# A two-block transformer kernel on Trainium2: one of four weight sums per pair moves from GpSimd to an adding transfer

## Chip, cores and metric

One Trainium2 chip, one core. The metric is the device time of one execution in microseconds (us). Engines: PE is TensorE (matmuls), PEld its weight loads, DVE is VectorE, ACT is ScalarE, POOL is GpSimd, SP is SyncE, which here only issues transfers.

## What is computed

Two blocks on 512 tokens of width 1024, all in float32: an S5 state-space mixer with a gated output, forgetting attention, then a hybrid layer of differential attention, a short convolution and memory attention. Between them stand three MLPs of hidden width 4096, and it is their second matmul that the change touches:

```python
def sqrelu_mlp(h, w1, w2):
    a = jnp.square(jax.nn.relu(h @ w1))
    return a @ w2
```

## The kernel before, in words

**Weights as slabs.** Every weight matrix is cut into slabs of 128 x 1024 (512 KB), 353 of them in a fixed order, which SP loads in that order into a ring of four buffers (`raw`, tile `w_raw`, line 493). A load waits until the buffer's last user is done. For float32 accuracy each weight is split in two parts: ACT copies it, rounded, to the high part (`w_hi`), DVE subtracts that from the weight for the low part (`w_lo`), and PE makes three matmuls (high x high, high x low, low x high; lines 625 to 627, or 812 to 814).

**The MLP.** Its hidden width is taken in quarters: up0, up1, down0, up2, down1, up3, down2, down3, of eight slabs each. An up stage is plain: a slab takes 24 matmuls of 128x512. Ten of the twelve down stages are done as *seven-product runs*: for two slabs at a time (a pair) the product of a 2 x 2 block of weights with a 2 x 2 block of the hidden values is made from seven products of sums in place of eight. There are nine runs: eight of four pairs, and one of eight pairs that ends the kernel (mlp3.down2 and down3), 40 pairs in all.

**A pair.** Slab a holds W11 and W12, slab b holds W21 and W22 (each 128x512). The seven weight operands (forms), in the order j = 0 to 6 in which they are used, are W11, W12, W11+W21+W22, W21+W22, W11+W21, W11+W12+W21+W22, W22. POOL makes the four sums (function `form_sums`, line 2683) from slabs in the ring, mostly in place:

- line 2694: T = w21 + w22, into a buffer T of its own (form 3)
- line 2696: w21 = w11 + w21 (form 4)
- line 2699: w11 = T + w11 (form 2); before it POOL waits until the low part of form 0 is made, since w11 is overwritten
- line 2702: w12 = w11 + w12 (form 5); before it, the low part of form 1

Before line 2694 POOL waits until both slabs have landed (semaphore `s_raw`), and from the second pair of a run on until DVE has made the low part of form 3 of the pair before, which frees T (`s_flo`, line 2692). Line 2691 leaves that out for the first pair of a run. The semaphore `s_wsum` counts finished sums; `SUM_OF` says after how many of a pair's sums form j can be made.

**Order around it.** ACT makes the high part of form j (line 1212) when the product four forms back is done, there being four half-size places for forms, and for j = 2, 3, 4, 5 when its sum is there. DVE follows with the low part (line 1754), each in turn with the additions of finished products into the residual `resid` (line 1778). PE makes twelve matmuls of 128x256 per product (lines 812 to 814) and waits at line 800 for the form's low part. All engines take their instructions in the order written. SP reloads slab a's buffer after the low part of form 5 and slab b's after that of form 6 (line 576). The forms of the first pair of a run are made during the up stage before it.

Of the kernel before, what the change touches and what calls it, by code (L numbers as in the profile page):

```python
# [24 lines left out]
ALU = mybir.AluOpType  # L25
# [3 lines left out]
D = 1024  # L29
L = 512  # L30
# [66 lines left out]
for _r in (Run(_s) for _s in RUNS):  # L97
    _r.forms, _r.prods, _r.sums, _r.adds = _forms, _prods, _sums, _adds
    _forms += _r.n + (2 if _r.exits else 0)
    _prods += _r.n  # L100
    _sums += 4 * _r.pairs
    _adds += (PRODS - 1) * _r.pairs
    for _n in _r.stages:
        RUN_OF[_n] = _r
    RUN_AT[_r.first], RUN_BEFORE[_r.first - 2] = _r, _r
# [20 lines left out]

ADDS = PRODS - 1
SEEN = [0, None, 1, 2, 3, 4, 5]
SUM_OF = {2: 3, 3: 1, 4: 2, 5: 4}
T2_, T1_, N3_, N4_, B21_, B22_, B11_ = range(PRODS)  # L130
MOVING = [B11_, B21_, T2_, T1_, N3_, B22_, N4_]

# [86 lines left out]
def two_blocks(nc, a):  # L219
# [107 lines left out]
    def sm(name, shape, dt=F32):  # L327
        nonlocal so
        n = int(np.prod(shape)) * 4
        n += -n % 32  # L330
        so += n
        assert so <= lim, (name, so, lim)
        return at(name, so - n, shape, dt)

    RB = sm("rms", [L])
    T, TSQ, APS = sm("t", [L]), sm("t2_sq", [4, L // 2]), sm("acc_psq", [4, L // 2])
# [37 lines left out]
    with ctx:  # L374
# [37 lines left out]
        def half_slot(t, h, n=1):  # L412

            return t[:, h // 2, h % 2 * L:(h % 2 + n) * L]

        def form_src(r, g):

            p, j = divmod(g, PRODS)
            a_, b_ = (r.first + 2 * p) % RAW, (r.first + 2 * p + 1) % RAW
            lo_, hi_ = slice(0, L), slice(L, D)  # L420
            return [raw[:, a_, lo_], raw[:, a_, hi_], raw[:, a_, lo_], T[:], raw[:, b_, lo_], raw[:, a_, hi_], raw[:, b_, hi_]][j]
# [6 lines left out]
        def raw_count(n):  # L428

            return 16 * (n // RAW + 1)  # L430

        def sem(name):
            return ctx.enter_context(nc.semaphore(name))
# [3 lines left out]
        s_used, s_evac = sem("slab_used"), sem("slab_evac")  # L437
        s_x, s_hid = sem("x_ready"), sem("hid_ready")
        s_prod, s_ev, s_fhi, s_flo, s_wsum = (sem(n) for n in ("product_done", "product_added", "form_hi", "form_lo", "form_sums"))
        s_hsq, s_hsum = sem("hid_squared"), sem("hid_sums_ready")  # L440
        s_t, s_h = sem("t_ready"), sem("h_ready")
        s_step, s_astep, s_pstep = sem("dve_step"), sem("act_step"), sem("pool_step")
# [756 lines left out]
        def _(act):  # L1199
            c = Counts()  # L1200

            def form_hi(r, g, n=1):

                p, j = divmod(g, PRODS)
                h = r.half(g)
                if j in SUM_OF:
                    act.wait_ge(s_wsum, r.sums + 4 * p + SUM_OF[j])
                else:
                    m = r.first + 2 * p + (j == 6)
                    act.wait_ge(s_raw[m % RAW], raw_count(m))  # L1210
                src = form_src(r, g) if n == 1 else raw[:, (r.first + 2 * p) % RAW, :]
                nc.scalar.activation(half_slot(WH, h, n), src, ACT.Copy).then_inc(s_fhi, n)  # L1212
# [7 lines left out]
            def split_hi(sl):  # L1220

                if sl.at + 2 >= NSLAB or sl.it is None and sl.at + 2 in EARLY: return
                if sl.it is None and sl.at in RUN_BEFORE:
                    act.wait_ge(s_used, sl.done())
                    form_hi(RUN_BEFORE[sl.at], 0, 2)
                    return
                if sl.it is None and sl.at + 1 in RUN_AT:
                    act.wait_ge(s_used, sl.done())
                    for g in (2, 3):
                        form_hi(RUN_AT[sl.at + 1], g)  # L1230
                    return
                b, r = (sl.at + 2) % 2, (sl.at + 2) % RAW
                act.wait_ge(s_raw[r], sl.raw_full(2))
                if sl.at >= 0:
                    act.wait_ge(s_used, sl.done())
                nc.scalar.activation(WH[:, b, :], raw[:, r, :], ACT.Copy).then_inc(s_hi, 1)  # L1236

            def forms_hi(r, behind=None):

                for g in range(r.n):  # L1240
                    act.wait_ge(s_prod, r.prods + g + 1)
                    if g + HALVES < r.n:
                        form_hi(r, g + HALVES)
                    elif r.exits:
                        exit_hi(r, g + HALVES - r.n)
                    if g == 16 and behind is not None:
                        behind()
# [54 lines left out]
            for first, x, y in ((0, XT, YT), (1, XTP, YTP)):  # L1302
# [5 lines left out]
                j = slice(first, first + CH)  # L1308
# [79 lines left out]
            for sl in slabs(act, c, "glu", {s_t: 2}, peel=1):  # L1388
                split_hi(sl)
                if sl.idx % 2:  # L1390
                    n = sl.chunk(2)
# [126 lines left out]
            for pair in range(HEADS // 2):  # L1518
                more, j = pair + 1 < HEADS // 2, 3 * pair + 3
# [1065 lines left out]
        def _(pool):  # L2585
            c = Counts()
            g_ = nc.gpsimd
# [95 lines left out]
            def form_sums(r):  # L2683

                for p in range(r.pairs):
                    a_, b_ = (r.first + 2 * p) % RAW, (r.first + 2 * p + 1) % RAW
                    w11, w12, w21, w22 = raw[:, a_, 0:L], raw[:, a_, L:D], raw[:, b_, 0:L], raw[:, b_, L:D]
                    f0 = r.forms + PRODS * p
                    for m in (r.first + 2 * p, r.first + 2 * p + 1):
                        pool.wait_ge(s_raw[m % RAW], raw_count(m))  # L2690
                    if p:
                        pool.wait_ge(s_flo, f0 - PRODS + 4)
                    n0 = r.sums + 4 * p
                    g_.tensor_tensor(T[:], w21, w22, ALU.add).then_inc(s_wsum, 1)  # L2694
                    pool.wait_ge(s_wsum, n0 + 1)
                    g_.tensor_tensor(w21, w11, w21, ALU.add).then_inc(s_wsum, 1)
                    pool.wait_ge(s_wsum, n0 + 2)
                    pool.wait_ge(s_flo, f0 + 1)
                    g_.tensor_tensor(w11, T[:], w11, ALU.add).then_inc(s_wsum, 1)
                    pool.wait_ge(s_wsum, n0 + 3)  # L2700
                    pool.wait_ge(s_flo, f0 + 2)
                    g_.tensor_tensor(w12, w11, w12, ALU.add).then_inc(s_wsum, 1)

            def mlp_sums(name):
                for q in range(QUARTERS):
                    r = RUN_OF.get(f"{name}.down{q}")
                    if r is not None and r.stages[0] == f"{name}.down{q}":
                        form_sums(r)
# [124 lines left out]
```

## Time and profile before

| | us |
|---|---|
| three runs, median (lowest to highest) | 2257.68 (2254.34 to 2259.59) |
| the profiled execution, its own time | 2259.0 |
| span of the profiled execution | 2257.3 |
| PE busy | 2219.8 (98%) |
| DVE busy | 1665.5 (74%) |
| ACT busy | 1077.8 (48%) |
| POOL busy | 456.5 (20%) |

The span runs from the first to the last instruction in the profile; the time of the same execution is 1.7 us longer. Busy counts instructions in work, not those that wait, issue a transfer or handle a semaphore. The granted clock is that of PE, 1.00 being 2.4 GHz.

### The profile page before, as it was taken

To read this page: it belongs to the slowest core of one execution; us is meant where nothing else is said; L and a number is where in the kernel's file an instruction comes from. 1 tells how busy PE (TensorE), PEld (TensorE's weight loads), DVE (VectorE), ACT (ScalarE), POOL (GpSimd) and SP (SyncE) were. 2 spreads that over 40 slices of the span, in tenths; PEclk is the share of its full clock that TensorE was granted. 3 is DMA by queue.
4 is the path that set the end of the run, shared out by engine and by line. 5 is a ranking of instruction groups with operands and counts; after the bars stand their busy time and mean duration, and the time that the engine had idled before them with its cause. 6 is when DMAs were issued, how large, how long until landed. Compare 5 with 4: busy or idle time off the path is not lost.

```text
span 2257.3 us, 31754 instructions
## 1 busy us (share of the span) xinstructions
PE 2219.8 (98%) x12018; PEld 1916.5 (85%) x12018; DVE 1665.5 (74%) x2601; ACT 1077.8 (48%) x1714; POOL 456.5 (20%) x330
## 2 busy tenths in 40 slices
PE   6999999999999999999999999999999999999999
PEld 5898789889788888989987788888888888898989
DVE  8965678867888886878657858884455657687787
ACT  4223444444477744444446736653344543544443
POOL 6502203313400030313330000002001004031334
PEclk9989999999999999999999999999999999999999
DMA  5564333233222223233232222124232223323323
GB/s 199 111 158 152 93 99 100 92 109 98 95 76 61 65 83 93 85 112 103 84 114 83 84 91 60 65 67 149 93 93 92 67 76 99 97 86 101 113 84 104
DMA packets 80165, 219.35 MB, mean 97 GB/s; under 512 B 18592, under 2 KB 28064, under 8 KB 79520
## 3 DMA queue, kind: packets, MB, share of 16 engines
q1 hardware_dynamic: 73568, 212.11, 30.5%
q10 hardware_dynamic: 6464, 5.47, 0.8%
q8 instruction: 83, 1.36, 0.2%
q14 instruction: 50, 0.41, 0.1%
HBM read 206.93 MB, written 6.29 MB: 94 GB/s over the span
## 4 chain that ended last, share of the span: by engine, by line
PE 68%; DVE 3%; ACT 1%; issue 1%; DVEq 0%; ACTq 0%
PE lin L625 16%; PE lin L627 16%; PE lin L626 16%; PE sc L812 2%; PE sc L813 2%; PE sc L814 2%; PE tr L812 2%; PE tr L814 2%; PE tr L813 2%; PE tr L899 1%; PE sc L1069 1%; PE tr L941 0%; PE tr L940 0%; PE sc L886 0%; PE sc L1070 0%
## 5 line engine op out<-in xcount | busy, mean ns | idle before, releaser
L625 PE MATMUL lin<-x_hi,w_hi 128*128 128x512 f32 x1472 | 580.8, 395 | 3.9 <-DVE w_lo L1810 2.2
L627 PE MATMUL lin<-x_hi,w_lo 128*128 128x512 f32 x1472 | 573.4, 390 | 0.0
L626 PE MATMUL lin<-x_lo,w_hi 128*128 128x512 f32 x1472 | 573.1, 389 | 0.0
L1236 ACT ACTIVATE w_hi<-w_raw 128x1024 fp32r<-128x1024 f32 x253 | 268.5, 1061 | 533.7 <-PE lin L627 518.4
L1810 DVE TENSOR_TENSOR w_lo<-w_raw,w_hi 128x1024 fp32r<-128x1024 f32 x253 | 329.2, 1301 | 98.1 <-ACT w_hi L1236 96.3
L625 PEld LDWEIGHTS lin<-x_hi,w_hi 128*128 128x128 f32 x1472 | 276.3, 188 | 66.9 <-DVE w_lo L1810 4.2
L627 PEld LDWEIGHTS lin<-x_hi,w_lo 128*128 128x128 f32 x1472 | 276.3, 188 | 58.2
L626 PEld LDWEIGHTS lin<-x_lo,w_hi 128*128 128x128 f32 x1472 | 276.5, 188 | 56.7 <-issue 1.2
L1212 ACT ACTIVATE w_hi<-w_raw 128x512 fp32r<-128x512 f32 (+1 forms) x231 | 149.4, 649 | 230.0 <-PE tr L814 64.2
L1754 DVE TENSOR_TENSOR w_lo<-w_raw,w_hi 128x512 fp32r<-128x512 f32 (+1 forms) x231 | 228.1, 988 | 7.4 <-ACT w_hi L1212 7.4
L812 PE MATMUL tr<-hid_hi,w_hi 128*128 128x256 f32 x560 | 159.3, 284 | 2.0 <-DVE resid L1778 1.9
L812 PE MATMUL sc<-hid_hi,w_hi 128*128 128x256 f32 x560 | 159.6, 285 | 0.7 <-DVE resid L1778 0.5
L814 PE MATMUL tr<-hid_hi,w_lo 128*128 128x256 f32 x560 | 158.4, 283 | 0.0
L814 PE MATMUL sc<-hid_hi,w_lo 128*128 128x256 f32 x560 | 158.3, 283 | 0.0
L2694 POOL TENSOR_TENSOR t<-w_raw 128x512 f32<-128x512 f32 x40 | 57.9, 1447 | 485.0 <-DMA w_raw<-w 424.2
L2055 DVE SCALAR_TENSOR_TENSOR t_sq<-lin,rms 128x512 f32<-128x512 f32 x96 | 66.2, 689 | 100.0 <-PE lin L627 99.9
L812 PEld LDWEIGHTS tr<-hid_hi,w_hi 128*128 128x128 f32 x560 | 107.1, 191 | 3.3 <-issue 3.1
L812 PEld LDWEIGHTS sc<-hid_hi,w_hi 128*128 128x128 f32 x560 | 107.0, 191 | 2.8 <-issue 1.8
L814 PEld LDWEIGHTS tr<-hid_hi,w_lo 128*128 128x128 f32 x560 | 107.1, 191 | 0.0
L814 PEld LDWEIGHTS sc<-hid_hi,w_lo 128*128 128x128 f32 x560 | 107.1, 191 | 0.0
L625 PE MATMUL lin<-q_hi,w_hi 128*128 128x512 f32 x256 | 99.7, 389 | 0.3 <-DVE w_lo L1810 0.3
L626 PE MATMUL lin<-q_lo,w_hi 128*128 128x512 f32 x256 | 99.6, 389 | 0.0
(520 smaller groups left out, 4570.0 us busy)
## 6 DMA issues: line engine op xcount, KB each, us to landing
w_raw<-w SPq DMA_DIRECT2D x353, 512.0 KB, 3.5
w_raw<-w_mem SPq DMA_DIRECT2D x16, 512.0 KB, 4.2
ssm_mt<-ssm_kp SPq DMA_DIRECT2D x64, 64.0 KB, 2.7
ssm_u<-x_a SPq DMA_DIRECT2D x1, 2048.0 KB, 11.0
kv_scratch<-mem_stage SPq DMA_DIRECT2D x8, 256.0 KB, 4.9
z_b<-z_scratch SPq DMA_DIRECT2D x4, 512.0 KB, 4.5
resid<-x_b SPq DMA_DIRECT2D x1, 2048.0 KB, 9.2
out<-resid SPq DMA_DIRECT2D x8, 256.0 KB, 3.3
```

Source lines behind the costliest of these rows:

```text
L625: nc.tensor.matmul(out, wh[:, w], xh[:, k, 0:cols], start=(k == 0), stop=False)
L626: nc.tensor.matmul(out, wh[:, w], xl[:, k, 0:cols], start=False, stop=False)
L627: last = nc.tensor.matmul(out, wl[:, w], xh[:, k, 0:cols], start=False, stop=(k == KC - 1))
L812: nc.tensor.matmul(out, wh[:, w], xh[:, k, :], start=fresh and k == 0, stop=False, skip_group_check=True)
L813: nc.tensor.matmul(out, wh[:, w], xl[:, k, :], start=False, stop=False, skip_group_check=True)
L814: last = nc.tensor.matmul(out, wl[:, w], xh[:, k, :], start=False, stop=(k == KC // 2 - 1), skip_group_check=True)
L1212: nc.scalar.activation(half_slot(WH, h, n), src, ACT.Copy).then_inc(s_fhi, n)
L1236: nc.scalar.activation(WH[:, b, :], raw[:, r, :], ACT.Copy).then_inc(s_hi, 1)
L1754: TT(half_slot(WL, h, n), src, f32(half_slot(WH, h, n)), ALU.subtract).then_inc(s_flo, n)
L1810: low = TT(WL[:, b, :], raw[:, r, :], f32(WH[:, b, :]), ALU.subtract)
L2055: STT(out=t, in0=LIN[sl.at % 2][:], scalar=0.0, in1=RB[:], op0=ALU.max, op1=ALU.mult).then_inc(s_evac, 1)
L2694: g_.tensor_tensor(T[:], w21, w22, ALU.add).then_inc(s_wsum, 1)
```

## The change

The first sum of a pair, T = w21 + w22, is taken from POOL's arithmetic. Instead POOL issues two transfers: one that copies W21 from the weights in DRAM into T, and, when that has landed, one that adds W22 from DRAM into T. Their landings are counted by a new semaphore, `form_added`. The sum w21 = w11 + w21 stands behind the issue of the first transfer; before w11 = T + w11 POOL waits for the second landing too. `s_wsum` now counts three sums per pair.

```diff
-    _sums += 4 * _r.pairs
+    _sums += 3 * _r.pairs
...
-SUM_OF = {2: 3, 3: 1, 4: 2, 5: 4}
+SUM_OF = {2: 2, 4: 1, 5: 3}
...
+        s_wadd = sem("form_added")
...
                 if j in SUM_OF:
-                    act.wait_ge(s_wsum, r.sums + 4 * p + SUM_OF[j])
+                    act.wait_ge(s_wsum, r.sums + 3 * p + SUM_OF[j])
+                elif j == 3:
+                    act.wait_ge(s_wadd, 32 * (r.sums // 3 + p + 1))
                 else:
                     m = r.first + 2 * p + (j == 6)
                     act.wait_ge(s_raw[m % RAW], raw_count(m))
...
                         pool.wait_ge(s_raw[m % RAW], raw_count(m))
                     if p:
                         pool.wait_ge(s_flo, f0 - PRODS + 4)
-                    n0 = r.sums + 4 * p
-                    g_.tensor_tensor(T[:], w21, w22, ALU.add).then_inc(s_wsum, 1)
+                    n0, t0, n = r.sums + 3 * p, 32 * (r.sums // 3 + p), r.first + 2 * p + 1
+                    pool.dma_start(T[:], a["w"][n][:, 0:L]).then_inc(s_wadd, 16)
+                    g_.tensor_tensor(w21, w11, w21, ALU.add).then_inc(s_wsum, 1)
+                    pool.wait_ge(s_wadd, t0 + 16)
+                    pool.dma_start(T[:], a["w"][n][:, L:D], accum_op=ALU.add).then_inc(s_wadd, 16)
+                    pool.wait_ge(s_wadd, t0 + 32)
                     pool.wait_ge(s_wsum, n0 + 1)
-                    g_.tensor_tensor(w21, w11, w21, ALU.add).then_inc(s_wsum, 1)
-                    pool.wait_ge(s_wsum, n0 + 2)
                     pool.wait_ge(s_flo, f0 + 1)
                     g_.tensor_tensor(w11, T[:], w11, ALU.add).then_inc(s_wsum, 1)
-                    pool.wait_ge(s_wsum, n0 + 3)
+                    pool.wait_ge(s_wsum, n0 + 2)
                     pool.wait_ge(s_flo, f0 + 2)
                     g_.tensor_tensor(w12, w11, w12, ALU.add).then_inc(s_wsum, 1)
```

## Rows read from the trace of the kernel before

**Rows 1.** The page, part 1: busy us (share of the span) xinstructions.

```profile
PE 2219.8 (98%) x12018; PEld 1916.5 (85%) x12018; DVE 1665.5 (74%) x2601; ACT 1077.8 (48%) x1714; POOL 456.5 (20%) x330
```

**Rows 2.** Waits: engine line waited for: us in total, times, longest.

```profile
PE tr L812 <- DVE resid L1778: 1.9, 4, 0.9
PE sc L812 <- DVE resid L1778: 0.5, 2, 0.3
...
ACT w_hi L1212 <- POOL w_raw L2699: 64.0, 31, 2.6
...
POOL t L2694 <- DVE w_lo L1754: 60.8, 30, 2.8
```

**Rows 3.** Timeline, PE: starts of pair, third product, next pair (start, us, ...).

```profile
365.20 0.28 PE L812 MATMUL sc<-hid_hi,w_hi 128*128 128x256 f32 x1
...
368.08 0.28 PE L812 MATMUL sc<-hid_hi,w_hi 128*128 128x256 f32 x1
...
375.28 0.28 PE L812 MATMUL tr<-hid_hi,w_hi 128*128 128x256 f32 x1
```

**Rows 4.** Timeline, DVE, then POOL, then ACT: the same pair's forms.

```profile
357.70 0.68 DVE L1754 TENSOR_TENSOR w_lo<-t,w_hi 128x512 fp32r<-128x512 f32 x1
...
362.86 0.68 DVE L1754 TENSOR_TENSOR w_lo<-w_raw,w_hi 128x512 fp32r<-128x512 f32 x1
...
365.78 1.73 DVE L1754 TENSOR_TENSOR w_lo<-w_raw,w_hi 128x512 fp32r<-128x512 f32 x1
...
367.76 0.68 DVE L1754 TENSOR_TENSOR w_lo<-t,w_hi 128x512 fp32r<-128x512 f32 x1
...
358.55 1.58 POOL L2694 TENSOR_TENSOR t<-w_raw 128x512 f32<-128x512 f32 x1 [1.65 <-DVE w_lo L1754]
360.21 1.63 POOL L2696 TENSOR_TENSOR w_raw<-w_raw 128x512 f32<-128x512 f32 x1
363.69 1.29 POOL L2699 TENSOR_TENSOR w_raw<-t,w_raw 128x512 f32<-128x512 f32 x1 [1.84 <-DVE w_lo L1754]
365.67 1.29 POOL L2702 TENSOR_TENSOR w_raw<-w_raw 128x512 f32<-128x512 f32 x1 [0.69 <-DVE w_lo L1754]
368.61 1.58 POOL L2694 TENSOR_TENSOR t<-w_raw 128x512 f32<-128x512 f32 x1 [1.65 <-DVE w_lo L1754]
...
365.07 0.64 ACT L1212 ACTIVATE w_hi<-w_raw 128x512 fp32r<-128x512 f32 x1 [1.91 <-POOL w_raw L2699]
```

**Rows 5.** Timeline, POOL: first pair of the first run.

```profile
329.17 1.29 POOL L2694 TENSOR_TENSOR t<-w_raw 128x512 f32<-128x512 f32 x1 [66.89 <-DMA w_raw<-w]
...
341.97 1.61 POOL L2699 TENSOR_TENSOR w_raw<-t,w_raw 128x512 f32<-128x512 f32 x1 [9.27 <-DVE w_lo L1754]
```

**Rows 6.** DMA issues: out<-in, engine, count, KB each, median us to landing.

```profile
w_raw<-w SPq DMA_DIRECT2D x353, 512.0 KB, 3.5
...
kv_scratch<-mem_stage SPq DMA_DIRECT2D x8, 256.0 KB, 4.9
...
out<-resid SPq DMA_DIRECT2D x8, 256.0 KB, 3.3
...
mem_k_raw<-kv_scratch ACTq DMA_DIRECT2D x4, 256.0 KB, 6.8
...
cols<-cols SPq DMA_DIRECT2D x1, 4.5 KB, 2.1
```

**Rows 7.** Tile w_raw, SP: load issues at 360.2 to 364.5 us (duration ns, first and last start).

```profile
L493 SPq DMA_DIRECT2D w_raw<-w x1: 327/327/327, 360.7 to 360.7; - x1
...
L493 SPq DMA_DIRECT2D w_raw<-w x1: 328/328/328, 362.4 to 362.4; - x1
```

**Rows 8.** Windows (us, busy PE, PEld, DVE, ACT, POOL, PEclk, DMA, GB/s); timeline PE.

```profile
40.00:50.00 10.00, 8.50 (x60) 7.53 (x59) 9.83 (x9) 4.28 (x8) 9.77 (x6) 1.00 0.36 100
...
144.00:146.00 2.00, 2.00 (x11) 2.00 (x11) 1.86 (x5) 0.60 (x1) 0.00 (x0) 0.50 0.00 0
...
139.87 4.76 PE L744 MATMUL tr<-ssm_s,ssm_cl 128*128 128x64 f32 x32 [1.19 <-DVEq L1995]
```

## The prediction

> **What bounds the kernel now.** The page comes first: TensorE (PE) is busy 98% of a span of 2257.3 us [rows 1], so nothing can be gained that isn't a wait of PE, and anything that makes PE wait costs its full length. The waits by engine say how little is left: in the seven-product runs the products (line 812) waited 1.9 and 0.5 us in all [rows 2]. What can be won there is 2.4 us. Measuring this kernel tells about 0.2% (4.5 us) from no change, so no gain worth the name is on offer; the question is what the change puts at risk.
>
> For that one pair of weight slabs is read engine by engine, the third of the first run. PE first: the pair begins at 365.20 us, its third product (j = 2) at 368.08, the next pair at 375.28 [rows 3]. A pair takes 10.08 us for 84 matmuls, 0.12 us each, a product 1.44 us.
>
> Then the engines that make its forms, to be followed by the clock [rows 4]:
> - DVE ends the low half of the form out of T (j = 3 of the pair before) at 357.70 + 0.68 = 358.38. This frees T.
> - POOL starts T = w21 + w22 at 358.55, 0.17 us later, then w21 = w11 + w21 at 360.21. Before w11 = T + w11 it waits for the low half of form 0 (362.86 + 0.68 = 363.54) and starts at 363.69. That ends at 364.98.
> - ACT, which had waited for this sum, makes the high half of form 2 from 365.07. DVE makes its low half from 365.78 to 367.51, and the low half of form 3, out of T, from 367.76 to 368.44. T is free again, and POOL starts the next T at 368.61.
>
> Two things are to be seen. First, form 2 is ready at 367.51 and PE wants it at 368.08: 0.57 us of slack. The 64.0 us that ACT waited for line 2699 in 31 waits [rows 2] already lie just ahead of PE. Second, there is a loop: T free, T made, w11 made, form 2, form 3, T free. It closes in 10.06 us, at the pace of PE. From "T free" to the start of the w11 sum it allows 363.69 - 358.38 = 5.31 us, of which T takes 1.58 and its neighbour 1.63.
>
> **The change, part by part.**
>
> Removed: 40 additions on POOL (line 2694), 1.58 us each in a steady pair. None ends a wait of PE; the w11 sum waited for DVE, not for T [rows 4]. Worth 0. DVE is held up less without it: beside a POOL sum its low half took 1.73 us (365.78, POOL at 365.67), where 0.68 is usual [rows 4]. But the T sum lay beside low halves that are ready long before PE wants them, so this too is 0; at most it is part of PE's 2.4 us.
>
> The w21 sum starts earlier, right behind the issue of the first transfer. It is needed for form 4, later than form 2: 0. Renumbered semaphores: 0. ACT's wait for T (form 3) moves to the transfer's semaphore; T has landed before w11 is summed, and form 2 is ahead of form 3 on ACT: 0.
>
> Added: two transfers of 256 KB per pair from DRAM, one behind the other. The first overwrites T, POOL waits until it has landed, the second adds into T, POOL waits again, and queued behind that second wait are the w11 sum and the w12 sum, for which ACT, DVE and PE wait in turn. The first transfer can't start before T is free: that wait stands. So the loop now runs: 0.17 us (the hop from DVE to POOL, taken for every hop), D1, 0.17, D2, 0.17, w11 sum.
>
> What D1 and D2 are, no row shows: nothing is issued by POOL in this kernel and no transfer adds. The landings that there are [rows 6]: 4.5 KB takes 2.1 us, 256 KB takes 3.3 (a store), 4.9 (a store) and 6.8 (a load on ACT's queue), and the 512 KB weight load takes 3.5. So size is not what sets them; 2.1 is a floor for anything and 6.8 the worst of 256 KB. For D1 I take 3.5, the weight load: same source, half the bytes, but a generator on POOL that must issue it. For D2 I take 4.9: it reads its target as well, and falls on the two weight loads for the next pair, issued at 360.7 and 362.4 in this pair [rows 7], while D2 would run from about 362.2 on.
>
> One thing is given back. The w12 sum today waits for form 1 and starts at 365.67, 0.69 us behind the end of the w11 sum, and holds up DVE's low half of form 2. When the w11 sum is late, form 1 is long done, the w12 sum follows at once and is over 0.6 us sooner, and so is that low half.
>
> The excess of the loop over today's is D1 + D2 + 3 x 0.17 - 5.31 - 0.6 = D1 + D2 - 5.4 us. With 3.5 + 4.9 it is 3.0 us, a pair of 13.1 us in place of 10.08. It is paid each time that T is handed from one pair to the next: 31 times (nine runs, 40 pairs, the first of each run not counted), as the 31 waits of ACT say [rows 2]. In the first pair of a run T is made long ahead: 329.17, against a w11 sum at 341.97, leaves 12.8 us [rows 5], which hides both transfers. The slack of PE, 0.57 us, is used up once in a run: 9 x 0.57 = 5 us. Sum: 31 x 3.0 - 5 = 88 us.
>
> Other queues: SP's weight loads are released by forms 5 and 6 and move with the loop; each has 3 us more until its pair needs it, in which 3.5 us loads [rows 6] can well be stretched by 512 KB more per pair: 0.
>
> The profiled execution took 2259.0 us, 1.3 above the median of the three runs (2257.7). 2259.0 + 88 = 2347, on the median 2346.
>
> **Weighed against the Trainium skill.** The rows say that a transfer of any size takes 2.1 to 6.8 us, and the sum above goes by them. The Trainium skill (DMA: Bandwidth & Descriptors, Anatomy of one DMA) gives for a transfer issued by GpSimd a fit of 2.0 us plus bytes over 436e3, an estimate of 2.6 us for 256 KB; two are 5.2, and by that the loop would just close and the change cost nothing. By the rows, 3.0 us a pair.
>
> **The rivals.**
> 1. Hidden, no change. The place is the 5.31 us between "T free" and the w11 sum; it decides at D1 + D2 = 5.4 us. For it: the smallest transfer lands in 2.1 us, so two could take 4.2. Against it: 256 KB never landed under 3.3 in a median here, the second transfer does more than a copy, and the first is followed on POOL by the w21 sum of 1.63 us, so that POOL looks for it no sooner. The time would be 2258, at best 2.4 us below. Chance 0.10. The fit of the Trainium skill (DMA: Bandwidth & Descriptors, Anatomy of one DMA) gives this case.
> 2. Transfers that add are far slower: D1 + D2 above 12.3 us. Then the 12.8 us of the first pairs run out as well, and the excess is 6.9 us or more: 31 x 6.9 - 5 = 209, 2467 us and up. For it: nothing shows the price of the addition, and 6.8 stands for one plain transfer. Chance 0.07.
> 3. PE waits some 3 us in 13, and its clock falls. Against it: at 40 to 50 us PE was idle 1.5 us of 10 and the granted clock stayed at 1.00 (2.4 GHz); it was at 0.50 (1.2 GHz) at 144 to 146 us, behind matmuls only 64 columns wide with a 1.19 us pause [rows 8], which the runs don't have. At 1.2 GHz a pair's matmuls would take 20.2 us; over 31 pairs 31 x 10.1 = 313, 2571 us at worst. A fall of a few us per pair would hide in the 3 us that PE waits anyway. Chance 0.03.
> 4. That the addition isn't made by the transfer but by something on POOL, or starts ahead of the free T: the code leaves no room for either; so it has no chance of its own.
>
> **How the numbers follow.** Forecast (the loop is the bound, D1 + D2 between 6.6 and 11.7): chance 0.80. Lower end: both 3.3, excess 1.2, 31 x 1.2 - 5 = 32, 2290. Upper end: 4.9 + 6.8, excess 6.3, 31 x 6.3 - 5 = 190, 2448. The range leaves out rival 1 below and rivals 2 and 3 above, 0.20 together. Slower by over 0.2%: 0.80 + 0.07 + 0.03 = 0.90. Rival 1 is split: 0.08 within 0.2%, and 0.02 for faster, should PE's 2.4 us and the freed DVE come to more than the rows show.
>
> **What would show it.** In the profile after: line 814 or 812 with PE waits of about 3 us behind DVE's low half (line 1754), 31 of them, some 90 us together; ACT's wait for the w11 sum near 5 us each instead of 2; POOL waiting behind DMA ahead of the w11 sum rather than behind DVE, except in the nine first pairs; starts of the first transfer 13 us apart within a run; PE's clock 1.00 throughout. The stages outside of the runs keep their length. I am wrong if the two landings together stay under 5.4 us, if PE waits at another form than the third, or if the first pair of a run waits too.

## The result, and the profile after

Median of four runs 2389.5 us (2381.3 to 2399.4), against 2257.9 us (2254.3 to 2259.6) of the kernel before on the same chip: ratio 1.061, 95% interval 1.058 to 1.063. The change costs 131.6 us. The forecast was 2346 us, so 88 of them: the loop was the right place, its excess was sized too small. The profiled execution took 2390.3 us, 0.8 above the median, with a span of 2388.6.

The page after, the busy times, then the issues of weight loads and of the transfers into T:

```profile
PE 2250.3 (94%) x12018; PEld 1946.0 (81%) x12018; DVE 1628.3 (68%) x2601; ACT 1070.7 (45%) x1714; POOL 438.7 (18%) x370
...
w_raw<-w SPq DMA_DIRECT2D x353, 512.0 KB, 3.6
t<-w POOLq DMA_DIRECT2D x80, 256.0 KB, 3.5
```

PE is busy 94% of the span instead of 98% [rows 1], and for 30.5 us more with the same 12018 matmuls, so part of them ran at a lower clock. The last line mixes the copy and the adding transfer; its median of 3.5 is that of neither, as will be seen.

The waits after (engine, line, waited for: us in total, times, longest), those of PE first:

```profile
PE tr L813 <- DVE resid L1781: 80.7, 20, 5.6
PE sc L813 <- DVE resid L1781: 21.6, 11, 5.5
...
ACT w_hi L1215 <- POOL w_raw L2704: 187.4, 31, 8.3
POOL w_raw L2704 <- DMA t<-w: 165.4, 30, 7.2
POOL w_raw L2704 <- DVE w_lo L1757: 79.5, 10, 8.6
```

Line 813 is the products' line (812 before), 2704 the w11 sum (2699 before); 2697 and 2700, in the rows further on, are the issues of the copy and of the adding transfer. PE waits 31 times, 102.3 us together, where it waited 6 times for 2.4 us [rows 2]: once each time that T is handed on. The profile names line 1781 and not the low half (line 1757) because the third product also waits until the first product has been added into `resid`, and DVE makes that addition right behind the low half of form 2; PE starts 0.15 us after the addition in 28 of the 31 handovers. ACT waits 6.0 us each time for the w11 sum instead of 2.1. POOL waits ahead of that sum for the landing in 30 cases, and for DVE in ten, the nine first pairs and one more, the third pair of the fourth run.

The timeline of POOL for the third and fourth pair of the first run (start, length, line, out<-in, in brackets the idle time before it):

```profile
352.26 0.60 POOL L2697 DMA_DIRECT2D t<-w  x1 [2.08 <-DVE w_lo L1757]
352.89 1.29 POOL L2698 TENSOR_TENSOR w_raw<-w_raw 128x512 f32<-128x512 f32 x1
355.51 0.87 POOL L2700 DMA_DIRECT2D t<-w  x1 [1.34 <-DMA t<-w]
360.28 1.28 POOL L2704 TENSOR_TENSOR w_raw<-t,w_raw 128x512 f32<-128x512 f32 x1 [3.90 <-DMA t<-w]
361.64 1.30 POOL L2707 TENSOR_TENSOR w_raw<-w_raw 128x512 f32<-128x512 f32 x1
365.01 0.60 POOL L2697 DMA_DIRECT2D t<-w  x1 [2.06 <-DVE w_lo L1757]
365.63 1.31 POOL L2698 TENSOR_TENSOR w_raw<-w_raw 128x512 f32<-128x512 f32 x1
368.00 0.89 POOL L2700 DMA_DIRECT2D t<-w  x1 [1.06 <-DMA t<-w]
376.13 1.25 POOL L2704 TENSOR_TENSOR w_raw<-t,w_raw 128x512 f32<-128x512 f32 x1 [7.25 <-DMA t<-w]
377.46 1.26 POOL L2707 TENSOR_TENSOR w_raw<-w_raw 128x512 f32<-128x512 f32 x1
```

From the issue of the copy to the w11 sum it is 8.02 us in the third pair and 11.12 in the fourth; before it was 5.14 [rows 4]. The copy lands after 3.0 and 2.7 us. What differs is the adding transfer, 4.7 and 8.1 us. What differs beside it lies on SP's queue. The issues of weight loads around the two (count, length in ns, first and last start):

```profile
L494 SPq DMA_DIRECT2D w_raw<-w x1: 328/328/328, 355.2 to 355.2; - x1
L494 SPq DMA_DIRECT2D w_raw<-w x1: 327/327/327, 356.8 to 356.8; - x1
L494 SPq DMA_DIRECT2D w_raw<-w x2: 327/328/328, 367.5 to 368.5; - x2
```

In the third pair the two loads of 512 KB were issued 0.3 us ahead of the adding transfer and 1.3 behind it, in the fourth 0.5 ahead and 0.5 behind. So it goes through the 31 handovers:

| loads beside the adding transfer | cases | landing, us |
|---|---|---|
| one 0.5 to 1.0 us ahead, the second at most 0.6 behind | 18 | 5.8 to 8.1, mean 7.0 |
| one ahead, the second 1.0 to 2.5 behind | 12 | 4.7 to 5.2 in nine, 6.8 to 7.0 in three, mean 5.4 |
| none (last pair of the kernel) | 1 | 3.8 |
| all | 31 | 6.3 on average |

The extremes as the issues show them (KB, us from issue to landing), at 368.0 and at 2369.6 us:

```profile
t<-w POOLq DMA_DIRECT2D x1, 256.0 KB, 8.1
...
t<-w POOLq DMA_DIRECT2D x1, 256.0 KB, 3.8
```

**Where the 131 us are.** The span divides into parts by the starts of matmuls and w11 sums. Nine runs, each from its first matmul to the start of its last: 409.1 us before, 549.9 after, +140.8. In them, from the first w11 sum of a run to its last, 329.8 and 461.4, +131.6 or 4.25 per handover. Behind the last w11 sum 103.2 and 111.8, +8.6. Between the runs nothing moved (1500.5 and 1500.6). Ahead of the first run the kernel after was 10.7 us shorter (its first matmul of a run at 333.9 instead of 344.6), and behind the last one 1.2 longer: 140.8 - 10.7 + 1.2 = 131.3, the difference of the spans. The 10.7 us are not the change's. The windows from 140 to 160 us, of before, then of after (us, busy PE, PEld, DVE, ACT, POOL, granted clock, DMA share, GB/s):

```profile
140.00:160.00 20.00, 20.00 (x105) 20.00 (x106) 6.25 (x15) 3.58 (x6) 0.00 (x0) 0.56 0.46 107
```

```profile
140.00:160.00 20.00, 20.00 (x167) 19.46 (x166) 9.75 (x18) 9.25 (x14) 0.00 (x0) 1.00 0.82 212
```

Before, PE ran at 0.56 of its clock there, after at 1.00, in a stretch that the change doesn't touch. Of the nine profiled executions of this study four have the low clock there, and their first run begins at 344.3 to 344.9 us; in the other five it begins at 333.9 to 340.2, and the three latest of these have a clock of 0.85 to 0.87 at 40 to 80 us. The kernel before by itself shows the same: nine of its executions on one chip took 2248.5 to 2252.8 us at a mean clock of 0.998 or more, or 2258.0 to 2260.3 at 0.995. So a profile of this kernel carries up to 11 us that belong to no edit. The experiments are therefore read by their nine runs as well as by their times.

### The profile page after: what moved, and what is told of

It reads as the page before. It is cut to its first block, busy times and chain, and to the rows that moved or that the text cites. A ratio compares the mean times of both kernels' runs of the same rounds, so it can differ in the third digit from the quotient of the medians.

```text
span 2388.6 us, 31794 instructions
## 1 busy us (share of the span) xinstructions
PE 2250.3 (94%) x12018; PEld 1946.0 (81%) x12018; DVE 1628.3 (68%) x2601; ACT 1070.7 (45%) x1714; POOL 438.7 (18%) x370
## 3 DMA queue, kind: packets, MB, share of 16 engines
q0 software_dynamic: 8960, 20.98, 3.9%
q10 hardware_dynamic: 6464, 5.47, 0.7%
## 4 chain that ended last, share of the span: by engine, by line
PE 60%; issue 4%; DVE 4%; ACT 2%; POOL 1%; DMA 1%; POOLq 0%; ACTq 0%; DVEq 0%
PE lin L626 15%; PE lin L628 15%; PE lin L627 15%; PE tr L813 2%; PE tr L814 1%; PE tr L815 1%; PE sc L813 1%; PE sc L815 1%; PE sc L814 1%; POOL w_raw L2704 1%; PE tr L900 1%; ACT w_hi L1215 1%; DVE resid L1781 1%; DMA t<-w 1%; DVE w_lo L1757 1%
## 5 line engine op out<-in xcount | busy, mean ns | idle before, releaser
L1757 DVE TENSOR_TENSOR w_lo<-w_raw,w_hi 128x512 fp32r<-128x512 f32 (+1 forms) x231 | 190.2, 824 | 131.5 <-ACT w_hi L1215 131.5
L813 PE MATMUL tr<-hid_hi,w_hi 128*128 128x256 f32 x560 | 175.8, 314 | 80.7 <-DVE resid L1781 80.7
L813 PEld LDWEIGHTS tr<-hid_hi,w_hi 128*128 128x128 f32 x560 | 123.1, 220 | 84.2 <-DVE w_lo L1757 73.3
L815 PE MATMUL tr<-hid_hi,w_lo 128*128 128x256 f32 x560 | 172.1, 307 | 0.0
L815 PEld LDWEIGHTS tr<-hid_hi,w_lo 128*128 128x128 f32 x560 | 122.7, 219 | 0.0
L2697 POOL DMA_DIRECT2D t<-w x40 | 24.1, 602 | 513.4 <-DMA w_raw<-w 437.7
L1781 DVE TENSOR_TENSOR resid<-resid,tr 128x256 f32<-128x256 f32 (+1 forms) x120 | 55.6, 463 | 73.2 <-PE tr L815 70.7
L814 PE MATMUL tr<-hid_lo,w_hi 128*128 128x256 f32 x336 | 104.2, 310 | 0.0
## 6 DMA issues: line engine op xcount, KB each, us to landing
ssm_u<-x_a SPq DMA_DIRECT2D x1, 2048.0 KB, 10.9
```

The source lines that it names most:

```text
L813: nc.tensor.matmul(out, wh[:, w], xh[:, k, :], start=fresh and k == 0, stop=False, skip_group_check=True)
L814: nc.tensor.matmul(out, wh[:, w], xl[:, k, :], start=False, stop=False, skip_group_check=True)
L815: last = nc.tensor.matmul(out, wl[:, w], xh[:, k, :], start=False, stop=(k == KC // 2 - 1), skip_group_check=True)
L1757: TT(half_slot(WL, h, n), src, f32(half_slot(WH, h, n)), ALU.subtract).then_inc(s_flo, n)
L1781: TT(out, out, bank, op).then_inc(s_ev, 1)
```

## The experiments

Each is an edit of the kernel after. "Loop" is the time from the first to the last w11 sum, summed over the nine runs; "tail" that from the last w11 sum of a run to the start of its last matmul. Ratios are against runs of the kernel before on the chip of the experiment (medians 2253.6 us for e1 to e4, 2258.0 for e5 and e6, 2250.3 for e7), and not against the first row.

| kernel | time, us | against before | nine runs | loop | tail | adding (second) transfer, mean of 31 |
|---|---|---|---|---|---|---|
| before | 2257.9 | | 409.1 | 329.8 | 103.2 | |
| after | 2389.5 | 1.061 | 549.9 | 461.4 | 111.8 | 6.3 |
| e1: POOL adds | 2267.2 | 1.005 | 422.3 | 342.7 | 103.1 | none |
| e2: two copies | 2338.2 | 1.037 | 502.4 | 417.7 | 108.0 | 4.9 |
| e3: loads held | 2342.9 | 1.038 | 496.6 | 413.4 | 106.5 | 4.2 |
| e4: PE filled | 2398.9 | 1.063 | 554.7 | 478.0 | 100.0 | 6.8 |
| e5: second T | 2354.6 | 1.043 | 505.5 | 420.6 | 108.3 | 6.4 (18 in the runs with one T) |
| e6: one transfer | 2269.8 | 1.006 | 427.7 | 348.0 | 103.1 | 4.0 |
| e7: order turned | 2396.8 | 1.063 | 555.7 | 465.4 | 113.9 | 6.4 |

**e1: the second transfer given back to POOL.** The copy of W21 stays, POOL adds W22.

```diff
-                    pool.dma_start(T[:], a["w"][n][:, L:D], accum_op=ALU.add).then_inc(s_wadd, 16)
-                    pool.wait_ge(s_wadd, t0 + 32)
+                    g_.tensor_tensor(T[:], T[:], w22, ALU.add).then_inc(s_tadd, 1)
+                    pool.wait_ge(s_tadd, r.sums // 3 + p + 1)
```

> T is still filled with W21 by POOL's transfer, but W22 is added by POOL from the loaded slab instead of by a second transfer. Loop theory (only the time between T free and the w11 sum counts): 0.17 + 2.9 + 0.17 + 1.6 = 4.9 us, under the 5.3 us that the loop of before allows, so no cost: 2258 us (2254 to 2264), PE's waits at line 813 back under 5 us. Rival (any transfer issued by POOL in the runs costs, wherever it lands): clearly above 2270 us.

Measured: 2267.15 us (2265.24 to 2268.15), ratio 1.0053 (1.0036 to 1.007). That is just above the 2254 to 2264 us expected of the loop, and below the rival's 2270. Nine tenths of the cost are gone with the second transfer. POOL's timeline, third pair, and DVE's low half of form 0:

```profile
354.65 0.55 POOL L2697 DMA_DIRECT2D t<-w  x1 [2.06 <-DVE w_lo L1757]
357.53 1.65 POOL L2700 TENSOR_TENSOR t<-t,w_raw 128x512 f32<-128x512 f32 x1 [1.00 <-DMA t<-w]
359.90 1.28 POOL L2704 TENSOR_TENSOR w_raw<-t,w_raw 128x512 f32<-128x512 f32 x1 [0.72 <-DVE w_lo L1757]
...
358.55 1.19 DVE L1757 TENSOR_TENSOR w_lo<-w_raw,w_hi 128x512 fp32r<-128x512 f32 x1
```

The waits for the w11 sum's operands:

```profile
POOL w_raw L2704 <- DVE w_lo L1757: 95.7, 40, 8.3
```

The copy and the addition are done before DVE's low half of form 0 is, in all 40 pairs: 5.25 us from the issue to the w11 sum, as much as before. So one transfer of 256 KB is hidden entirely. The 13.2 us that the runs are longer are therefore not its landing. The rows show what changed beside it: the addition on POOL now lies beside DVE's low half of form 0, which takes 1.19 us where it took 0.68 [rows 4], and the w11 sum waits for just that. The next T begins 5.3 us behind the w11 sum rather than 4.9: T is free no later, but the row of the issue begins 0.6 us after that, where the T sum began 0.2 us after. No run tried either by itself.

**e2: the addition taken out of the second transfer.** Both transfers copy, so T holds W22 alone and form 3 is computed from that.

```diff
-                    pool.dma_start(T[:], a["w"][n][:, L:D], accum_op=ALU.add).then_inc(s_wadd, 16)
+                    pool.dma_start(T[:], a["w"][n][:, L:D]).then_inc(s_wadd, 16)
```

> Both transfers are plain copies, the second without the addition, so T holds W22 alone and the sums that use it are other numbers. Three theories of why the second transfer took 4.6 to 8.1 us. The addition itself costs it all: the second copy lands in 2.9 us like the first, excess 0.4 us a pair, 31 x 0.4 - 5 = 7, about 2265 us. Weight loads that are under way stretch any transfer: the second lands in 5 to 7 us in the pairs after the first, time 2340 to 2390 us. Both, in part: 2.9 us stretched to about 4, 31 x 1.5 - 5 = 42, about 2300 us.

Measured: 2338.16 us (2335.04 to 2346.56), ratio 1.0366 (1.0348 to 1.0384), at the lower end of what was expected if the loads stretch any transfer. The issue of the longest landing, at 371.6 us:

```profile
t<-w POOLq DMA_DIRECT2D x1, 256.0 KB, 6.5
```

The second copy took 4.9 us on average and up to 6.5 beside the loads, though it adds nothing, and 2.9 in the last pair, which has none. Against the adding transfer's 6.3 that is 1.4 us less: 31 x 1.4 = 43, and the loop is 43.7 shorter. The addition is a third of the cost; the greater part stays without it.

**e3: the loads held until T has landed.** SP waits for the next T before it issues the loads that forms 5 and 6 have released.

```diff
                     sp.wait_ge(s_flo, r.forms + PRODS * p + 6 + second)
+                    if p + 1 < r.pairs:
+                        sp.wait_ge(s_wadd, 32 * (r.sums // 3 + p + 2))
```

> SP's loads of the slabs after the next pair wait until the adding transfer of the next pair has landed, so none is under way beside it. If the loads stretch it: it lands in about 3.8 us in every pair (as it did in the last pair of the kernel, which has no loads beside it), excess 2.9 + 3.8 - 5.4 = 1.3 us, 31 x 1.3 - 5 = 35, about 2295 us (to 2310, should held loads come late), clock 0.99 or more. If the spread of 4.6 to 8.1 us is the addition's own: no gain, about 2390 us or more.

Measured: 2342.86 us (2331.72 to 2349.11), ratio 1.0377 (1.034 to 1.0414). The waits:

```profile
POOL t L2699 <- DMA w_raw<-w: 477.4, 26, 68.9
...
POOL w_raw L2706 <- DMA t<-w: 103.4, 30, 4.5
```

With no load beside it the adding transfer lands in 3.7 to 5.3 us, 4.2 on average. That is 2.0 us less, 31 x 2.0 = 62 us. The loop gained only 48.0: the first line has 26 waits of POOL for weight loads, where the nine that begin a run would be enough. The held loads came too late for the next pair, and the next T was issued 0.5 us later on average, 14 us in all. So the result lies between the two expectations; the first had allowed up to 15 us for late loads, but took 3.8 us for the landing and, like the prediction, too little for the rest of the loop. e2 and e3 together make a table of four, means of the second transfer in us:

| | no load beside it | two loads beside it |
|---|---|---|
| copies | 2.9 | 4.9 (e2) |
| adds | 4.2 (e3) | 6.3 (after) |

The addition costs 1.3 to 1.4, the loads some 2.0, and in these means the two add up. They are means over unlike cases, though: with the second load at most 0.7 us behind, the second transfer took 5.2 us as a copy (23 cases of e2) and 7.0 as an addition (18 cases of the kernel after); with it 1.0 to 2.5 us behind, 4.1 (7 cases) and 5.4 (12). So beside two close loads the addition costs 1.8, not 1.3, and the sum of the two is a rough one.

**e4: PE kept busy in its wait.** Twenty matmuls into a bank that nothing reads stand ahead of the third product of each pair but the first; they compute nothing of the result.

```diff
+                    if p and j == 2:
+                        for i in range(20):
+                            own = hid_hi(q, i % 4)
+                            nc.tensor.matmul(LIN[0][:, 0:L // 2], own[:, i % 4, 0:P], own[:, i % 4, :], start=True, stop=True)
```

> PE makes 20 matmuls of 128x256 (2.4 us) into a bank that nobody reads, ahead of the third product of every pair but the first, where it waits otherwise. If the falls of the clock behind the longer waits cost time: the clock goes from 0.976 to 0.99 or more and up to 30 us come back, 2360 to 2370 us. If the low clock is hidden in waits: unchanged at 2390 us, or more by what the fill doesn't find covered.

Measured: 2398.92 us (2393.42 to 2400.55), ratio 1.0633 (1.0614 to 1.0652), the second of the two expectations. This asks what the low clock costs. After the change, two products that waited, by PE's timeline:

```profile
363.97 0.35 PE L813 MATMUL sc<-hid_hi,w_hi 128*128 128x256 f32 x1 [1.02 <-DVE resid L1781]
...
379.75 0.55 PE L813 MATMUL tr<-hid_hi,w_hi 128*128 128x256 f32 x1 [5.47 <-DVE resid L1781]
```

Behind the second of them, in windows of 3 us (seventh number: granted clock):

```profile
376.00:379.00 3.00, 0.00 (x0) 0.00 (x0) 0.86 (x1) 1.52 (x3) 2.52 (x2) 0.90 0.00 0
379.00:382.00 3.00, 2.25 (x10) 2.28 (x11) 1.81 (x4) 0.67 (x2) 0.00 (x0) 0.50 0.00 0
382.00:385.00 3.00, 3.00 (x16) 3.00 (x15) 1.02 (x2) 0.63 (x1) 0.00 (x0) 0.50 0.15 20
385.00:388.00 3.00, 3.00 (x26) 3.00 (x26) 2.30 (x5) 1.27 (x2) 0.00 (x0) 0.97 0.55 193
```

Behind the wait of 5.47 us PE ran at 0.50 (1.2 GHz) for some 5 us and then at full clock (2.4 GHz); behind the wait of 1.02 it stayed at 1.00. Within the nine runs PE was busy 41.3 us longer than before with the same matmuls, which fits such falls; ahead of the first run it was 10.9 us less, and the two make the 30.5 us of the page. In e4 the mean clock rose from 0.976 to 0.989 and the tail fell from 111.8 to 100.0 us, but the kernel was no faster: the loop grew by 16.6 us. PE's waits with the fill in place:

```profile
PE tr L817 <- DVE resid L1785: 35.6, 17, 3.5
PE sc L817 <- DVE resid L1785: 19.3, 8, 3.3
```

Those 54.9 us and the fill, 620 matmuls of 0.12 us or 74 us, are 129 in place of 102: PE still stood for as long as T took, and longer. The adding transfer's mean rose to 6.8, and 31 x 0.5 is the 16 us of the loop. So the low clock costs time only behind the last handover of a run, where PE alone is left: 111.8 - 100.0, about 12 us of 132. Inside the loop it is hidden: from the w11 sum to the next free T it took 4.66 us in the kernel after and 4.64 with the fill. The longer landings fit that the fill moved the loads together, since ten of the eleven cases with the second load over 1.0 us behind had it within 1.5 us, and six of twelve without the fill; that was not tried by itself.

**e5: a second T.** In the three runs that have the room (13 of 31 handovers) pairs take turns between two buffers, and the transfers of a pair are issued one pair ahead.

```diff
+    TB2 = (T, at("t_twin", P1 * KB, [L]))
...
+                    if 0 < p < r.pairs - 1:
+                        copy(p + 1)
+                    pool.wait_ge(s, t0 + 32)
+                    pool.wait_ge(s_wsum, n0 + 1)
+                    pool.wait_ge(s_flo, f0 + 1)
+                    g_.tensor_tensor(w11, t[:], w11, ALU.add).then_inc(s_wsum, 1)
+                    if 0 < p < r.pairs - 1:
+                        add(p + 1)
```

> In the three runs that begin with a down2 stage (13 of the 31 handovers of T) a second buffer for T lies where x_hi is free by then, so the two transfers of a pair are under way while the T of the pair before is still in use; the other six runs keep the changed order. If the waits for the transfers are the cost: the three runs took 44.9, 44.1 and 103.3 us from the first w11 sum to the last instead of 31.7, 31.7 and 75.3, and 54 us less some 4 us for the second pair (whose copy must wait for PE to be done with x_hi) come back: about 2205 + 135 = 2340 us. If the transfers cost by being there (their bytes beside the loads, or GpSimd's work for them): no change, about 2390 us.

Measured: 2354.57 us (2346.12 to 2356.09), ratio 1.0429 (1.0393 to 1.0466). POOL's timeline in the second such run, and the wait for the w11 sum by the waits:

```profile
556.50 0.59 POOL L2705 DMA_DIRECT2D t_twin<-w  x1 [0.85 <-DVE w_lo L1767]
560.78 1.28 POOL L2727 TENSOR_TENSOR w_raw<-t,w_raw 128x512 f32<-128x512 f32 x1 [3.69 <-DVE w_lo L1767]
562.01 0.85 POOL L2710 DMA_DIRECT2D t_twin<-w  x1
572.25 1.29 POOL L2727 TENSOR_TENSOR w_raw<-t_twin,w_raw 128x512 f32<-128x512 f32 x1 [6.81 <-DVE w_lo L1767]
```

```profile
POOL w_raw L2727 <- DVE w_lo L1767: 77.4, 16, 7.2
```

In the 16 pairs of these runs the w11 sum waits for DVE, never for a landing. The three runs take 41.9, 41.9 and 92.3 us; before they took 40.5, 40.5 and 84.1, after the change 55.3, 52.7 and 111.6. So 43.5 of 54.5 us come back once nobody stands in the handover, with the same 32 transfers in place. They land sooner here, the adding ones in 4.3 us on average, as they are now issued 1.7 to 2.8 us away from the loads; but no landing is waited for. This shows that the cost is the loop through T: the traffic, and POOL's work for it, can account for at most the other 11 us of these three runs. The other six runs stayed as they were after the change. The kernel fell 15 us short of the 2340 expected. In its profile the nine runs give back 44 of the 50 us, and the stretch ahead of the first run was in the low clock again, 10.7 us longer than in the kernel after. In the 8-pair run 8.2 us remain, and what holds them isn't settled. One row of the second such run is a low half of DVE beside two sums of POOL:

```profile
562.87 3.13 DVE L1767 TENSOR_TENSOR w_lo<-w_raw,w_hi 128x512 fp32r<-128x512 f32 x1
```

**e6: one transfer.** POOL copies w21 into T from its weight buffer, where it already is, and one adding transfer brings W22.

```diff
-                    pool.dma_start(T[:], a["w"][n][:, 0:L]).then_inc(s_wadd, 16)
+                    g_.tensor_copy(T[:], w21).then_inc(s_tadd, 1)
+                    pool.wait_ge(s_tadd, r.sums // 3 + p + 1)
+                    pool.dma_start(T[:], a["w"][n][:, L:D], accum_op=ALU.add).then_inc(s_wadd, 16)
                     g_.tensor_tensor(w21, w11, w21, ALU.add).then_inc(s_wsum, 1)
-                    pool.wait_ge(s_wadd, t0 + 16)
-                    pool.dma_start(T[:], a["w"][n][:, L:D], accum_op=ALU.add).then_inc(s_wadd, 16)
-                    pool.wait_ge(s_wadd, t0 + 32)
+                    pool.wait_ge(s_wadd, t0 + 16)
```

> POOL copies W21 from the loaded slab into T (about 1.3 us), and one adding transfer brings W22; only one landing is left between T free and the w11 sum. Loop theory: 0.2 + 1.3 + 0.2 + 6.3 + 0.2 = 8.2 us in place of 9.7 and of 5.3 before: 31 x (8.2 - 5.3) = 90, less 5 of slack and some 6 that the DVE gives back, plus up to 10 for the clock, 2335 to 2350 us. Rival (the second landing is slow because it follows the first into the same place): the single one lands in about 3.8 us, 31 x 0.4, under 2275 us.

Measured: 2269.81 us (2267.11 to 2277.23), ratio 1.0064 (1.004 to 1.0088), far below the theory's own number and where the rival had it. The rival's reason is not borne out, though: in e3 the adding transfer does follow a copy into the same place and lands in 4.2 us on average, against 4.0 here. The adding transfer by itself is hidden. POOL's timeline, the issue's landing, and the loads nearest to it:

```profile
349.70 0.92 POOL L2697 COPY t<-w_raw 128x512 f32<-128x512 f32 x1 [1.64 <-DVE w_lo L1757]
350.92 0.87 POOL L2699 DMA_DIRECT2D t<-w  x1 [0.30 <-POOL t L2697]
351.52 1.58 POOL L2700 TENSOR_TENSOR w_raw<-w_raw 128x512 f32<-128x512 f32 x1
355.70 1.29 POOL L2704 TENSOR_TENSOR w_raw<-t,w_raw 128x512 f32<-128x512 f32 x1 [2.59 <-DVE w_lo L1757]
```

```profile
t<-w POOLq DMA_DIRECT2D x1, 256.0 KB, 3.6
```

```profile
L494 SPq DMA_DIRECT2D w_raw<-w x2: 328/328/328, 353.7 to 354.6; - x2
```

The expectation had put this transfer among the loads. But it is issued some 1.4 us after T is free, where the second one of the change was issued after 3.9, and the loads come 2.8 and 3.7 us behind it; it lands in 3.6 to 4.6 us, and the w11 sum waited for DVE in 39 of 40 pairs. The nine runs are 18.6 us longer than before. The times differ by only 11.8: the median of the kernel before is here one of its executions at a mean clock of 0.995, while five of e6's six have 0.998 or more. These 18.6 us are not the landing; the rows point again at POOL's work beside DVE. The low half of form 5, beside the issue and the w21 sum, took 2.54 us, and the low halves of forms 6 and 0 follow it without a pause.

```profile
351.13 2.54 DVE L1757 TENSOR_TENSOR w_lo<-w_raw,w_hi 128x512 fp32r<-128x512 f32 x1
```

**e7: the order of issue turned.** If the adding transfer suffers only since a load stands ahead of it, it should be quick when it is issued first. SP holds the loads until POOL has issued it, not until it has landed.

```diff
                     pool.dma_start(T[:], a["w"][n][:, L:D], accum_op=ALU.add).then_inc(s_wadd, 16)
+                    pool.sem_inc(s_iss, 1)
...
                     sp.wait_ge(s_flo, r.forms + PRODS * p + 6 + second)
+                    if p + 1 < r.pairs:
+                        sp.wait_ge(s_iss, r.sums // 3 + p + 2)
```

> The changed kernel, but SP issues the loads that a pair releases only once POOL has issued the adding transfer of the next pair, so the order in which they are issued is turned: transfer, load, load instead of load, transfer, load. If a load that was issued first is what stretches the transfer: it lands in about 4 us (3.6 to 4.6, as the single one did with loads behind it), 0.2 + 2.9 + 0.2 + 4.1 + 0.2 = 7.6 us from T free to the w11 sum in place of 9.7; 31 x (7.6 - 5.3) - 5 = 66, plus a few for the clock, 2325 us (2315 to 2335), below the variant that held the loads until the landing. If any load under way beside it stretches it, before or behind: 6 to 7 us as now, 2375 to 2395 us.

Measured: 2396.78 us (2389.22 to 2407.35), ratio 1.063 (1.0592 to 1.0668). At 379.2 us, the landing and the two loads behind it:

```profile
t<-w POOLq DMA_DIRECT2D x1, 256.0 KB, 7.7
```

```profile
L494 SPq DMA_DIRECT2D w_raw<-w x2: 327/354/382, 379.3 to 379.7; - x2
```

Both loads were issued behind it, by 0.1 and 0.5 us, and it still took 7.7. With the loads so close behind, the landings are 5.6 to 7.9; with the second one 1.1 us or more behind, 5.4 to 6.1; with none, 4.2. So issuing the transfer first is no help. It is not shown that the order does not matter, for what was turned is the order of issue, not that of the packets. In the 3.2 us behind that issue only the loads moved (queue, kind, packets, MB, share; POOL's queue is q0 and has no line):

```profile
q1 hardware_dynamic: 120, 0.49, 58.2%
```

Across e7 the first packet of a load moved 1.0 to 1.4 us behind the issue of the transfer, and the transfer's own first packet 3.1 to 4.1 us behind it; with no load near it was 1.6 to 1.9 (e3). In e6, with the loads 2.8 us behind, the transfer had its 4.0 us. So the landings are long when the packets of loads are in flight ahead of the transfer's and beside them; which of the two does it stays open.

## Why the prediction was right, and where its size was off

**The bound, right.** PE stood, 31 times, at the third product, behind form 2; the place, the count and the chain (T free, T landed, w11 sum, form 2) came out as written. The 102.3 us of PE's waits stand against "some 90". The first pairs of the runs hid both transfers in their 12.8 us, as said: 12.3 to 12.7 after. That it is the handover that costs is shown by e1 and e5.

**The removed addition, worth 0: right as to the sum, incomplete as to what hides behind it.** DVE's busy time fell by 37.2 us with no gain to be seen, as PE waited elsewhere. e1 and e6 point at the other side: with POOL's work moved by a microsecond or two, onto low halves that the w11 sum then waits for, the nine runs were 13.2 and 18.6 us longer, and no landing was waited for. The prediction gave DVE's share in POOL's timing a worth of 0 in every placement. In this change that was harmless.

**The term that was mis-sized: D2.** The sum took the two landings as 3.5 + 4.9 = 8.4 us. They were 2.9 and 6.3, so 9.2: the copy 0.6 less, the adding transfer 1.4 more, 0.8 net. The 4.9 was read off a store's row [rows 6], with the argument that the transfer reads its target as well and meets the two loads. Both causes were real (e2, e3), but 4.9 pays for just one of them: a copy beside the loads takes 4.9, an addition without them 4.2, and both together 6.3. Starting from the copy's 2.9, 1.4 and 2.0 had to be put on top of each other. Why the loads stretch a landing is open.

**The give-back of 0.6, nearly right, and lost again in the hops.** The w12 sum did follow at once, but it still lies beside DVE's low half of form 2: that took 1.13 us at 378.14 after the w11 sum at 376.13.

```profile
378.14 1.13 DVE L1757 TENSOR_TENSOR w_lo<-w_raw,w_hi 128x512 fp32r<-128x512 f32 x1 [6.28 <-ACT w_hi L1215]
```

That is shorter than the 1.73 us of before, and from the w11 sum to the free T it took 4.66 us on average instead of 5.14: 0.5 given back. But the sum took 0.17 us for each of three hops, a value read between DVE and a sum of POOL. The issue of the copy began 0.60 us behind the free T, the second issue 0.33 behind the first landing, the w11 sum 0.08 behind the second: 1.0 in place of 0.5. And before, from the free T to the w11 sum was 5.5 us on average, not the 5.3 of the pair that was read. Together: 0.8 for the landings, 0.5 for the hops, 0.1 for the give-back, less 0.2, make the excess 3.0 + 1.25 = 4.25 us, the loop's figure, and 31 x 1.25 = 39 us of the miss.

**The 5 us taken off for slack, wrong in sign.** The slack of 0.57 us was misread: the third product also waits for the addition into `resid` behind the low half, which DVE made at 367.43.

```profile
367.43 0.41 DVE L1778 TENSOR_TENSOR resid<-resid,sc 128x256 f32<-128x256 f32 x1
```

It ended at 367.84, 0.24 us ahead of PE's start [rows 3]; in the kernel after PE started 0.14 us behind it at the soonest, so 0.1 us was free. The ends of the runs brought 8.6 us more and their beginnings 0.6, instead of 5 less. With the fill of e4 the ends were 3.2 us shorter than before, so the low clock behind the last wait of a run made the difference, 12 us. That is 14 us of the miss. 88 + 39 + 14 = 141 us, the growth of the nine runs; the profile shows 131.3, since the stretch ahead of the first run, for its clock, happened to be 10.7 us longer before, and the one behind the last run 1.2 shorter.

**The loads cost 0: right, the other way round.** They were in time in the kernel after; what was not asked is what they do to the transfer. The prediction priced "512 KB more beside the loads" for the loads only.

**Rival 1, the hidden transfers, fell.** It needed 5.4 us for two; two copies take 5.8 even where nothing is beside them. The estimate of 2.6 us from the fit of the Trainium skill (DMA: Bandwidth & Descriptors, Anatomy of one DMA) is near what the first copies show in the kernel after, 2.7 to 3.2, and would make the copy a better term than my 3.5. The fit has no term for an addition or for loads under way, and there the runs show 3.5 to 8.9. **Rival 2**, above 12.3 us, fell too: the worst pair was 10.8. **Rival 3** came about in kind and not in size. The clock did fall to 0.50 behind the long waits, for which the chance of 0.03 was too small, and the prediction had itself written that a fall of a few us would hide in PE's waits. In the middle of the runs it does; at their ends it costs the 12 us.

**The signs.** "The clock 1.00 throughout" was wrong. PE's waits were to end with the low half (line 1754) and ended with the addition right behind it. ACT's wait was to be near 5 us and was 6.0. The transfer starts were to be 13 us apart and were 12.8 to 15.9, but 18.1 to 19.2 from the first pair of a run to the second. The stages between the runs kept their length; the one ahead of them did not, through no doing of the change.

**Open.** Why three adding transfers with the second load 1.0 to 1.5 us behind took 6.8 to 7.0 and others 4.7 to 5.0; whether a transfer whose packets lead those of close loads would be quick; how the addition itself is done in a transfer; the 8.2 us left in e5's long run. No version tried beats the kernel before: the nearest are e1 and e6, 0.5 and 0.6% slower by their times.

## What to carry to other kernels

Where a buffer is remade inside a loop that already closes at the pace of the bounding engine, a transfer may only take its place if its landing, beside whatever else is in flight at that moment, fits the same gap: one did here (e1, e6), two in a row did not. Price a landing as a base plus a term for every cause (addition, loads in flight), each added and taken as the least, price the hop to an issue by itself, and look for the loads' issue times next to the issue that it would have. If it can't fit, a second buffer takes the landing off the loop, as e5 did for four fifths of the cost.

## What the runs showed of the hardware

- A copy of 256 KB issued by POOL landed in 2.7 to 3.4 us with little or nothing beside it (first transfers of the kernel after, e1 and e2), in 4.9 on average beside two loads of 512 KB (e2). With addition it was 4.2 (e3) and 6.3 (after). The row of an issue was mostly 0.55 to 0.60 us long, with addition 0.86 to 0.89; the copy's began 0.60 us behind the end of the DVE work that it waited for, where a sum of POOL began 0.20 behind.
- A copy of 256 KB moved as 80 packets and an adding transfer as 144 (6400 in all in e2, 8960 in the kernel after). The first packet moved 1.3 to 1.5 us behind the issue for the first copies (after), 1.6 to 1.9 for an addition alone (e3), and 1.9 to 3.9 beside the loads (after).
- Issuing the adding transfer 0.1 us ahead of the loads instead of 0.5 to 1.0 behind the first made no difference (e7, mean 7.0 us in both with the second load close); the packets of the loads still moved first.
- DVE's 0.68 us subtraction took 1.1 to 1.7 us beside one POOL sum, and 2.5 and 3.1 beside two pieces of POOL's work in a row (e6, e5). The Trainium skill (SBUF — State Buffer, SBUF: two separate sides) describes a port pair that the two engines share and lock for a whole instruction. The low half of 1.73 us at 365.78 agrees: it began beside a sum of POOL and ended 0.55 us behind that sum's end [rows 4]. In e6 both were slower at once, the sum with 1.58 us instead of 1.29 and the low half with 2.54.
- The granted clock in a stretch that no edit touches differed between executions of nearly the same program, 0.53 to 0.56 or 1.00 at 140 to 160 us, and the stretch ahead of the first run by up to 11 us of 2260. That is nearly e1's whole effect on the time (13.5 us) and as large as e6's (11.8).
